# Expert weights moved in six transfers of 2 MB per expert in place of twelve of 1 MB

## What was changed

Two neighbouring chunks are loaded by one transfer of 2 MB into the same places in SBUF. There are six semaphores in place of twelve. TensorE waits once for both chunks of a pair, before it uses the first, and SyncE issues a pair's load once both chunks have been released. TensorE's products, their order and the place of each weight stay the same.

```diff
-        self.arrived = [held.enter_context(nc.semaphore(f"chunk{i}_arrived")) for i in range(CHUNKS)]
+        self.arrived = [held.enter_context(nc.semaphore(f"two_chunks{j}_arrived")) for j in range(CHUNKS // 2)]
...
-        for i in range(CHUNKS):
-            sp.dma_start(self.w[:, i], self.source[0, i]).then_inc(self.arrived[i], 16)
+        for j in range(CHUNKS // 2):
+            sp.dma_start(self.w[:, 2 * j:2 * j + 2], self.two(0, j)).then_inc(self.arrived[j], 16)
+
+    def two(self, expert, j):
+        return self.source[expert, 2 * j:2 * j + 2].rearrange("c p n -> p c n")
...
-                    for i in range(CHUNKS):
-                        takes(sp, s["last_used"] if i == CHUNKS - 1 else s["used"])
-                        sp.dma_start(w[:, i], weights.source[after, i], cond=(after != here)).then_inc(arrived[i], 16)
+                    for j in range(CHUNKS // 2):
+                        takes(sp, s["used"])
+                        takes(sp, s["last_used"] if j == CHUNKS // 2 - 1 else s["used"])
+                        sp.dma_start(w[:, 2 * j:2 * j + 2], weights.two(after, j), cond=(after != here)) \
+                            .then_inc(arrived[j], 16)
...
-                        if k % 2 == 0:
-                            takes(pe, arrived[i], 16)
+                        if k % 4 == 0:
+                            takes(pe, arrived[i // 2], 16)
...
-                        takes(pe, arrived[i], 16)
+                        if q == 0:
+                            takes(pe, arrived[i // 2], 16)
```

## What the kernel has to compute

```python
def expert_block(args):
    e, x_b = args
    gu = x_b @ w_gu[e] + b_gu[e]
    gate = jnp.minimum(gu[..., ::2], SWIGLU_LIMIT)
    up = jnp.clip(gu[..., 1::2], -SWIGLU_LIMIT, SWIGLU_LIMIT)
    return ((up + 1.0) * (gate * jax.nn.sigmoid(SWIGLU_ALPHA * gate))) @ w_dn[e] + b_dn[e]
...
yb = lax.map(expert_block, (block_exp, xb)).reshape(n_slots, D)
```

## The kernel as it stood

| What | Value |
|---|---|
| median of 3 runs | 3021.24 us (3015.28 to 3026.99) |
| span of the profiled execution | 3015.6 us |
| TensorE busy over the span | 2563.5 us (85%) |
| gate and up products, L1459, x3008 | 668.2 us busy, 38.2 us idle before them |
| down products, L1485, x1504 | 344.5 us busy, 54.3 us idle before them |
| issues of `expert_w`, L1433 and the first load | 576, 1024.0 KB each |
| HBM read over the span | 735.14 MB |

### Its profile

How to read it: one execution, slowest core, us unless ns; L and a number is a source line. 1 busy time by engine, 2 the same in 40 slices (tenths; PEclk the granted TensorE clock), 3 DMA queues, 4 the chain that set the end, 5 groups by cost and what they waited for, 6 DMA issues and landing times. The chain is left out here.

```text
span 3015.6 us, 51583 instructions
## 1 busy us (share of the span) xinstructions
PE 2563.5 (85%) x19250; PEld 1284.8 (43%) x19250; DVE 1010.8 (34%) x2275; ACT 773.6 (26%) x1750; POOL 344.5 (11%) x332
## 2 busy tenths in 40 slices
PE   5888888665889984989898988998999599678998
PEld 3455555453554442333333333333333254355444
DVE  2163747453358334222222222222222412444012
ACT  3133334341240021222222222222222401355000
POOL 0030304030150000000000000000000201254000
PEclk8997989886899996999999999999999699888999
DMA  6000000001228215899999999499968421001121
GB/s 244 26 27 24 6 24 7 2 3 58 84 79 340 85 43 212 337 388 388 426 390 391 386 390 404 160 384 390 425 263 345 163 84 67 20 2 64 56 81 58
DMA packets 114041, 552.29 MB, mean 183 GB/s; under 512 B 12865, under 2 KB 16449, under 8 KB 62434
## 3 DMA queue, kind: packets, MB, share of 16 engines
q1 hardware_dynamic: 96994, 508.70, 41.6%
q10 hardware_dynamic: 10752, 20.43, 2.0%
q0 software_dynamic: 6144, 20.98, 1.9%
HBM read 735.14 MB, written 16.52 MB: 249 GB/s over the span
## 5 line engine op out<-in xcount | busy, mean ns | idle before, releaser
L1459 PE MATMUL moe_gu_ps<-expert_w,xgT 128*64 128x512 f32 x3008 | 668.2, 595 | 38.2 <-PEq L1424 38.2
L1459 PEld LDWEIGHTS moe_gu_ps<-expert_w,xgT 128*64 128x64 f32 x3008 | 253.0, 137 | 444.0 <-issue 443.7
L1485 PE MATMUL moe_down_ps<-expert_w,actT 128*64 128x512 f32 x1504 | 344.5, 597 | 54.3 <-PEq L1424 54.3
L1545 DVE TENSOR_TENSOR biased<-moe_gu_ps,b_gu 128x512 f32<-128x512 f32 x94 | 65.1, 692 | 616.5 <-DVEq L1424 616.5
L1485 PEld LDWEIGHTS moe_down_ps<-expert_w,actT 128*64 128x64 f32 x1504 | 117.0, 136 | 221.4 <-issue 221.4
L1506 ACT ACT_TABLE_LOAD x47 | 60.3, 1283 | 381.6 <-ACTq L1424 381.6
L1510 ACT COPY actT<-moe_act_ps 128x256 f32<-128x256 f32 x94 | 35.0, 372 | 376.2 <-ACTq L1424 376.2
L1386 ACT ACTIVATE xgT<-moe_xg_ps,ffn_shift,ffn_gain 128x64 f32<-128x64 f32 x384 | 118.9, 423 | 41.1 <-PE moe_xg_ps L1380 41.1
L1439 POOL COPY tokens<-token_of 128x1 uint32 x47 | 8.5, 182 | 1039.0 <-POOLq L1424 1039.0
L509 PE MATMUL b2p_ps<-b_w,b_hT 128*128 128x512 f32 (+1 forms) x320 | 121.3, 542 | 2.8 <-PEq L66 2.8
L509 PE MATMUL b2g_ps<-b_w,b_hT 128*128 128x512 f32 x256 | 112.3, 602 | 0.7 <-PEq L57 0.7
(11 more groups left out here) (585 smaller groups left out, 3697.3 us busy)
## 6 DMA issues: line engine op xcount, KB each, us to landing
expert_w<-in_w_experts SPq DMA_DIRECT2D x576, 1024.0 KB
late_w<-in_w_late SPq DMA_DIRECT2D x12, 2048.0 KB, 8.8
b_w<-in_w_in SPq DMA_DIRECT2D x10, 2048.0 KB, 7.7
begin_w<-in_w_ada SPq DMA_DIRECT2D x6, 2048.0 KB, 17.7
slot_rows<-yb ACTq DMA_DIRECT2D x94, 128.0 KB, 6.2
mix_w<-in_w_in_tok SPq DMA_DIRECT2D x5, 2048.0 KB, 9.9
x<-in_w_rkv SPq DMA_DIRECT2D x4, 1536.0 KB, 6.3
mix_w<-in_w_out SPq DMA_DIRECT2D x2, 2048.0 KB, 8.4
```

The lines of the kernel that those rows point to most:

```text
L1459: last = nc.tensor.matmul(ps_gu[SLOTS * j:SLOTS * j + SLOTS, half, :], xgT[:, k, :], w[:, i, at:at + 512], start=(k == 0), stop=(k == KD - 1),
L1485: last = nc.tensor.matmul(ps_dn[SLOTS * j:SLOTS * j + SLOTS, :], actT[:, half, q, SLOTS * a:SLOTS * a + SLOTS], w[:, i, at:at + 512], star ...
L1545: step(nc.vector.tensor_tensor(biased[:, :], ps_gu[:, half, :], b_gu[:, half, :], ALU.add))
```

## On the chip

New time over old: 1.012, so slower.

The changed kernel takes 3054.51 us (median of 4 runs, 3048.01 to 3060.99) against 3018.26 us for the kernel before on the same chip: a ratio of 1.012, with a 95% interval from 1.0096 to 1.0144, or 36 us more. The profiled execution has a span of 3054.3 us against 3015.6.

The account below looks back on a forecast made before the run. The prediction took TensorE's pace and the saturated DMA to limit the expert stage in alternation. Its terms, 25 + 4 - 7 = +22 us, gave 3043 us, with a range of 3026 to 3056 us.

Parts of the forecast that it names:

- Two limits in alternation: Expert stage: TensorE needs 23.4 us a turn, DMA is 95 to 97% busy; seven of 47 turns wait for weights.
- 3.6 us for each of seven long runs: Both ends of a run without pause in loading: first transfer 1.74 us later, end 1.84 us later; 25 us in all.
- That the delay ends at the last pair: End of a run: last pair comes when chunk 11 came, leaving TensorE two chunks of down products, 1.84 us more.
- 1 us for each of four short runs: Runs with two changes of expert that just escape a wait: the same shift costs 1 us each, 4 us in all.
- 7 us back from fewer, larger transfers: Between transfers in a run: saving 1% of 94 us, 1 us for each of seven runs, 7 us back.
- The strongest way to the other side: Weight loads: 2 MB transfers stream 5% faster, each run saves 4.7 us against 3.6 lost; stage gains 8 us, 3013 us.

## Afterwards

### Why the prediction was right in its main term and wrong in two

**The main cause.** A run is a series of turns in which the expert changes each time, so that weights are loaded without a pause: seven long runs of four turns, whose last turn waits for weights, and four short ones of three. The change delays both ends of a run: the weights' queue starts late because the first transfer waits until two chunks are used, and TensorE resumes late because it waits for two chunks and then still has both to compute. It is not the size of the transfers. With both waits as in the change but the transfers left at 1 MB the kernel took 3056.8 us, ratio 1.013; the change has 3054.5 and 1.012. With only TensorE's waits made per pair the expert stage grew by 19.2 us, with only the releases made per pair by 17.7, and with both, as the change has them, by 36.5. That the sum fits is partly luck: for long runs the halves sum to more than the whole (4.4 us for 3.65), for short ones to less (1.5 for 2.85), presumably because a short run's slack absorbs part of either delay alone.

**Two limits in alternation: right.** TensorE's 23.4 us a turn and the saturated DMA take turns, and the loss sits where one hands over to the other. The stage's 36.5 us are seven long runs of 3.65 us and four short ones of 2.85.

**3.6 us for each of seven long runs (1.74 for the late start, 1.84 for the late end), 25 us: right in size.** The long runs grew by 3.65 us, 25.5 in all. What the DMA engines moved less comes to 1.77 us at the full rate at their start and 1.81 us at their end. The start's part is not all the late first release that I forecast, though: a kernel whose only late release was that of chunks 0 and 1 lost 1.00 us there, and one whose only pairs were chunks 2-3 and 4-5 lost 0.76.

**That the delay ends at the last pair: right in size, not in place.** I had TensorE wait last for chunks 10 and 11. In the waiting turn it waits last for chunks 6 and 7 and then needs 13.20 us to the end of the turn, where 11.50 us followed its last clear wait, for chunk 7, before. The down part of a turn lasts 9.7 us for four chunks, about the pace at which they come (2.5 us each), so it is the last gate and up pair that decides.

**1 us for each of four short runs, 4 us: the term that was mis-sized most.** They lost 2.85 us each, 11.4 in all. I took them to have over 2 us to spare and never read that from rows; worked out from the outcome they had about 0.75 (3.6 less 2.85). What the DMA engines lost agrees: 1.78 us at the start of a short run, as in a long one, but 1.16 at its end. Either delay alone cost a short run little: 0.4 us with the late release, 1.1 with the late wait.

**7 us back from fewer, larger transfers: wrong, nothing came back.** 2 MB and 1 MB transfers gave 103.70 and 103.60 us for a long run, and both move about 427 GB/s when the queue is full. The trace of before held no evidence for this term: in a waiting turn the DMA share was 1.01 over 19.8 us (1583.38 to 1603.18), so there was no idle time between transfers to save. The strongest way to the other side that I named, 5% faster streaming and 3013 us, rested on the same thing and falls with it. The Trainium skill, page "DMA: Bandwidth & Descriptors", section "Bandwidth", lists 341 GB/s for one transfer of 1 MB and 425 for one of 16 MB, and advises at least 1 MiB for each transfer. The trace differs for 1 MB transfers in a full queue: 425 GB/s over the 19.8 us of gate and up products in a waiting turn before (1583.38 to 1603.18). What a transfer costs alone was not measured here; if it costs something, that is hidden where others are queued behind it.

**The sum.** 25 + 4 - 7 = 22 us was forecast; 25.5 + 11.4 + 0 less 0.5 elsewhere = 36.5 us was measured in the stage. 3043 us was forecast with a range up to 3056, and 3054.5 measured, near its upper end, because the two side terms erred the same way. That the range held it is luck by a small margin: it was built on 3021.24 us for the kernel before and so reached to +35 us, while the change cost 36 us over the 3018.26 measured beside it.

**What stays open.** With the late release alone a long run lost 2.3 us and not 1.75: 1.89 at the start and 0.39 at the end. The 0.76 us that two pairs in the middle cost at the start should have been nearly nothing, since TensorE frees a chunk every 1.74 us and the DMA engines need 2.46 us to fill one (1 MB of 1024 KB at 427 GB/s). The rate does fall once more about eleven microseconds into a run, to 238 GB/s for one microsecond in the changed kernel; why was not found.

### What to carry to other kernels

When transfers are queued behind one another, merging two of them saves nothing; what counts is how soon the queue gets its first transfer after a pause, and how much work is left for the engine once it has what it last waited for. Here coarser waits and releases cost about one chunk's compute at each of these hand-overs. In between they were not free either: two paired releases in the middle cost 0.76 us a run, and one wait of 3.95 us cost 1.8 us more by a lower clock. Count the hand-overs in the trace, and read the slack of the stretches that just escape a wait: they pay too once it is used up.

### What the runs showed of the hardware

**A wait of 2.3 us can halve TensorE's clock.** In the expert stage of the kernel before, no turn after the first shows a lower clock; its waits for weights are at most 1.2 us. In the changed kernel, after 2.27 us of idle time at 1606.09, the windows read

```profile
1606.00:1608.00 2.00, 1.91 (x6) 0.83 (x8) 0.00 (x0) 0.00 (x0) 0.00 (x0) 0.58 1.02 427
1608.00:1610.00 2.00, 2.00 (x8) 0.65 (x6) 0.00 (x0) 0.00 (x0) 0.00 (x0) 0.56 1.01 426
1610.00:1612.00 2.00, 2.00 (x12) 0.70 (x10) 0.41 (x1) 0.00 (x0) 0.00 (x0) 1.00 1.02 430
```

and 32 products take 8.81 us for 7.07. It cost nothing there, since TensorE waits 1.29 us for the next pair anyway; six of the seven waiting turns of the changed kernel show it, and the seventh, with a wait of 2.33 us, does not. In a kernel in which only chunks 6 and 7 shared a wait (and chunks 0 and 1 a release), the long wait came last, nothing absorbed it, and three of seven long runs lost 1.7 to 3.0 us. Its waits of 2.94 to 2.99 us came out both ways, so the length of the wait alone does not decide.

**Two waits in a row cost TensorE time.** Twelve waits as six pairs of two, one right behind the other, made every turn that waits for nothing 0.30 us longer (23.66 for 23.36). Six single waits for a semaphore that both transfers raise cost nothing (23.36).

**DMA engines may finish apart.** In the kernel that loads chunks 2-3 and 4-5 by 2 MB and the rest by 1 MB, the last data of a run trickle in for about 2 us. In the long run below this is at 33 GB/s, near one sixteenth of the full rate (427 / 16 = 27); half-microsecond windows of the other six mostly show 16 to 100 GB/s. Windows of 1 us ahead of the end of a waiting turn at 1617.27:

```profile
1611.27:1612.27 1.00, 1.00 (x8) 0.24 (x4) 0.76 (x1) 0.00 (x0) 0.00 (x0) 1.00 0.43 180
1612.27:1613.27 1.00, 0.75 (x4) 0.20 (x2) 0.00 (x0) 0.12 (x1) 0.00 (x0) 1.00 0.08 33
1613.27:1614.27 1.00, 0.46 (x3) 0.23 (x5) 0.00 (x0) 1.00 (x4) 0.18 (x1) 1.00 0.08 33
```

I read this as one or a few of the sixteen engines running on alone, which is not shown: no view here splits the data by engine. The Trainium skill, page "DMA: Bandwidth & Descriptors", section "Why a DMA increments its semaphore by 16 and not by 1", says that the engines of a transfer finish independently and that only the full count means that all has landed; the trickle would agree. Whether it delayed a pair was not tried.
